# Attention by pairs of an even and an odd head: interleaved scores, normalised probabilities, values as the stationary operand

## The edit

- Groups 2p and 2p+1, even and odd heads, are a pair. Their scores are issued as one piece into two banks, an even head and an odd one in turn; TensorE waits for both banks first. The masks become one wide matmul for each bank (the two halves of `neg_bf` change places for that).
- A new VectorE step `rec` makes the reciprocal, one gap behind `max` in its list. Twelve new GpSimd steps per layer, `pn`, multiply `prob` by it, 128x512 each. The transposes `pt` wait for `pn`.
- `pv` has one entry for each pair. The values are stationary (64 columns), the transposed probabilities move (128), and even and odd heads write partitions 0-63 and 64-127 of the bank in turn. That is already the layout of `o_A` and `o_C`: ScalarE copies it there. `ot`, `otok` and VectorE's scaling go.
- The shifts and delays that were written for attention steps go; the tiles' and the RWKV steps' places stay.

```diff
@@ -91,9 +91,10 @@

 def _attn(x, g0):
     out = []
-    for g in range(6):
-        out += [(g0 + 2 * g, "sc", x, g), (g0 + 2 * g + 2, "pt", x, g), (g0 + 2 * g + 3, "pv", x, g)]
-    return out + [(g0 + 7, "ot", x, 0), (g0 + 15, "ot", x, 1)]
+    for p in range(3):
+        out += [(g0 + 4 * p, "sc", x, 2 * p), (g0 + 4 * p, "sc", x, 2 * p + 1)]
+        out += [(g0 + 4 * p + 3, "pt", x, 2 * p), (g0 + 4 * p + 3, "pt", x, 2 * p + 1), (g0 + 4 * p + 4, "pv", x, p)]
...
-    ("nrt", "y"): 0.5, ("nss", "k"): -1, ("ot", "A", 1): 1, ("ot", "C", 1): 0.5, ("pt", "C", 1): 1, ("pv", "A", 0): 1,
-    ("pv", "C", 1): 1, ("pv", "C", 5): 0.5, ("rs", 0, 0, 0): 1, ("rs", 0, 0, 1): 1, ("rs", 0, 1, 0): 1.5,
+    ("nrt", "y"): 0.5, ("nss", "k"): -1, 
+    ("rs", 0, 0, 0): 1, ("rs", 0, 0, 1): 1, ("rs", 0, 1, 0): 1.5,
...
-    ("act", "ghi", "B"): 1, ("act", "ghi", "C"): 1, ("act", "icl", 1): 1, ("act", "pt", "A", 4): -2,
-    ("act", "pt", "A", 5): -1, ("act", "qt", "Ak", 0): -1, ("dve", "bmul", "bB0"): -1, ("dve", "bmul", "bC1"): 1,
+    ("act", "ghi", "B"): 1, ("act", "ghi", "C"): 1, ("act", "icl", 1): 1, 
+    ("act", "qt", "Ak", 0): -1, ("dve", "bmul", "bB0"): -1, ("dve", "bmul", "bC1"): 1,
...
-    on_act = ("vec", "dec", "icl", "nrt", "vt", "qt", "sc", "pt", "ot", "w1", "w2", "bt", "cp", "cy", "cen")
+    on_act = ("vec", "dec", "icl", "nrt", "vt", "qt", "sc", "pt", "pv", "w1", "w2", "bt", "cp", "cy", "cen")
...
+                if w[1] == "sc" and eng == "dve":
+                    out += [(n + 1, "rec") + w[2:]]
...
-POOL_ORDER = [(0, k) for k in ("zero", "cx", "rnk", "arr", "rk", "kt", "lm1", "lm2", "states", "rny", "addC0", "addC1")]
+POOL_ORDER = [(0, k) for k in ("zero", "cx", "rnk", "arr", "rk", "kt", "pn A 0", "pn A 1", "pn A 2", "pn A 3", "lm1", "pn A 4", "pn A 5",
+                               "pn C 0", "pn C 1", "lm2", "pn C 2", "pn C 3", "pn C 4", "pn C 5", "states", "rny", "addC0", "addC1")]
...
-LINKS = dict(dve=95, pool=1)
+LINKS = dict(dve=83, pool=1)
...
-    c[:, C_NEG:C_NEG + P] = np.where(k <= q, 0, -1e30)
-    c[:, C_NEG + P:C_NEG + 2 * P] = np.where(k > q, 0, -1e30)
+    c[:, C_NEG:C_NEG + P] = np.where(k > q, 0, -1e30)
+    c[:, C_NEG + P:C_NEG + 2 * P] = np.where(k <= q, 0, -1e30)
...
         v_c, roped, rswap, kdup = sb("v_c", 256), sb("roped", 1024), sb("rswap", 512), sb("kdup", 512)
-        prob, pT, otok = sb("prob", 1024), sb("pT", 1024), sb("otok", 512)
+        prob, pT = sb("prob", 1024), sb("pT", 1024)
         S = [None, q_tr[:, 0:512], q_tr[:, 512:1024], k_tr[:, 0:512]]
...
-                    if l >= 0 and i >= 4:
-                        e, m = release(WORK[i - 4][1:])
-                        pe.wait_ge(done[e], at(e, *m))
-                    elif l >= 0:
-                        e, m = release([v for v in WORK if WIDX[v[1:]] % 4 == i][-1][1:])
-                        pe.wait_ge(done[e], at(e, *m, back=True))
+                    if kind == "sc" and a[1] % 2:
+                        return
+                    for i4 in (i, i + 1) if kind == "sc" else (i,):
+                        if l >= 0 and i4 >= 4:
+                            e, m = release(WORK[i4 - 4][1:])
+                            pe.wait_ge(done[e], at(e, *m))
+                        elif l >= 0:
+                            e, m = release([v for v in WORK if WIDX[v[1:]] % 4 == i4][-1][1:])
+                            pe.wait_ge(done[e], at(e, *m, back=True))
                     if kind == "nxt":
                         t, h = a
...
                     elif kind == "sc":
-                        t, hs = heads_of(a[1])
+                        x_, t = a[0], heads_of(a[1])[0]
                         keys = P * (t + 1)
                         pe.wait_ge(bf_ready, 2)
-                        pe.wait_ge(act_done, at("act", "qt", a[0] + "k", 1))
-                        for i2, h in enumerate(hs):
-                            p0, j = 64 * (h % 2), h // 2
-                            kj = j if a[0] == "A" else h // 4
-                            mm(b[:, i2 * keys:(i2 + 1) * keys], q_tr[p0:p0 + 64, j * SEQ + t * P:j * SEQ + (t + 1) * P],
-                               k_tr[p0:p0 + 64, kj * SEQ:kj * SEQ + keys], start=(i2 == 0), stop=False, skip_group_check=True)
-                        for i2, h in enumerate(hs):
-                            if t == 1 and a[0] == "C":
-                                mm(b[:, i2 * keys:i2 * keys + P], id_bf[:, :], neg_bf[:, P:2 * P], start=False, stop=False, skip_group_check=True)
-                            last = mm(b[:, (i2 + 1) * keys - P:(i2 + 1) * keys], id_bf[:, :], neg_bf[:, 0:P], start=False,
-                                      stop=(i2 == len(hs) - 1), skip_group_check=True)
+                        pe.wait_ge(act_done, at("act", "qt", x_ + "k", 1))
+                        pair = (b, wb[(i + 1) % 4])
+                        evens, odds = heads_of(a[1])[1], heads_of(a[1] + 1)[1]
+                        for i2, h_pair in enumerate(zip(evens, odds)):
+                            for bank, h in zip(pair, h_pair):
+                                p0, j = 64 * (h % 2), h // 2
+                                kj = j if x_ == "A" else h // 4
+                                mm(bank[:, i2 * keys:(i2 + 1) * keys], q_tr[p0:p0 + 64, j * SEQ + t * P:j * SEQ + (t + 1) * P],
+                                   k_tr[p0:p0 + 64, kj * SEQ:kj * SEQ + keys], start=(i2 == 0), stop=False, skip_group_check=True)
+                        n2 = len(evens)
+                        for bank in pair:
+                            if t == 1 and x_ == "C":
+                                o, m2 = bank[:, :], neg_bf[:, :].unsqueeze(1).to_broadcast([P, n2, 2 * P])
+                            else:
+                                o = bank[:, :].rearrange("p (n k) -> p n k", n=n2)[:, :, keys - P:keys]
+                                m2 = neg_bf[:, P:2 * P].unsqueeze(1).to_broadcast([P, n2, P])
+                            mm(o, id_bf[:, :], m2, start=False, stop=True, skip_group_check=True).then_inc(pe_done, 1)
+                        return
                     elif kind == "pt":
-                        pe.wait_ge(act_done, at("act", "exp", *a))
+                        pe.wait_ge(pool_done, at("pool", f"pn {a[0]} {a[1]}"))
                         for q in range(4):
                             o = (a[1] % 2) * 512 + q * P
                             last = tr(b[:, q * P:(q + 1) * P], prob[:, o:o + P], ident)
                     elif kind == "pv":
-                        t, hs = heads_of(a[1])
-                        pe.wait_ge(act_done, at("act", "pt", *a))
-                        pe.wait_ge(act_done, at("act", *(("Av",) if a[0] == "A" else ("vc",))))
-                        for i2, h in enumerate(hs):
+                        x_, p_ = a
+                        t, hs = heads_of(2 * p_)
+                        pe.wait_ge(act_done, at("act", "pt", x_, 2 * p_ + 1))
+                        pe.wait_ge(act_done, at("act", *(("Av",) if x_ == "A" else ("vc",))))
+                        for i2, h0 in enumerate(hs):
                             for kb in range(t + 1):
-                                o = (a[1] % 2) * 512 + (i2 * (t + 1) + kb) * P
-                                v = v_a[:, kb * W5 + h * HD:kb * W5 + (h + 1) * HD] if a[0] == "A" else \
-                                    v_c[:, kb * P + (h // 4) * HD:kb * P + (h // 4 + 1) * HD]
-                                last = mm(b[:, i2 * HD:(i2 + 1) * HD], pT[:, o:o + P], v, start=(kb == 0), stop=(kb == t))
-                    elif kind == "ot":
-                        pe.wait_ge(dve_done, at("dve", "pv", a[0], 1 if a[1] == 0 else 5))
-                        for j in range(4):
-                            last = tr(b[:, j * P:(j + 1) * P], otok[:, j * P:(j + 1) * P], ident)
+                                for par in range(2):
+                                    h, o = h0 + par, par * 512 + (i2 * (t + 1) + kb) * P
+                                    v = v_a[:, kb * W5 + h * HD:kb * W5 + (h + 1) * HD] if x_ == "A" else \
+                                        v_c[:, kb * P + (h // 4) * HD:kb * P + (h // 4 + 1) * HD]
+                                    last = mm(b[64 * par:64 * par + 64, i2 * P:(i2 + 1) * P], v, pT[:, o:o + P],
+                                              start=(kb == 0), stop=(kb == t))
                     elif kind == "rs":
...
                         act.wait_ge(dve_done, at("dve", "max", x_, g))
+                        if g >= 2 or x_ == "C":
+                            act.wait_ge(dve_done, at("dve", "rec", *((x_, g - 2) if g >= 2 else ("A", g + 4))))
+                            act.wait_ge(pe_done, at("pe", "pt", *((x_, g - 2) if g >= 2 else ("A", g + 4))))
                         if x_ == "C":
                             A(esk[:, o4:o4 + len(hs)], esk[:, o4:o4 + len(hs)], ACT.Exp)
...
-                            act.wait_ge(dve_done, at("dve", "pv", x_, g - 2))
```

(38 more changed lines are left out.)

9 lines of the change are left out of this document (5 added, 4 removed), and 2 rows, old and new, of the table SHIFT.

## What the kernel has to compute

```
h = x @ w_in                                   # cut into q,k,v,z for A and C; r,k,v,lora,z for B; three gates
A: softmax(q k^T / 8, causal) v                # 8 heads of 64; one block of 256 keys, so plain causal attention
B: RWKV-7 time mixing                          # 8 heads of 64, delta-rule state, token shift, group norm
C: softmax with a sink, window 128, 2 kv heads # 8 query heads of 64
merged = sum_i sigmoid(g_i) * ((o_i * silu(z_i)) @ w_branch_i)
x = layer_norm(ALPHA * x + merged @ w_out)
```

## Baseline

| | us |
|---|---|
| median of 3 runs | 763.04 |
| lowest and highest run | 760.86 and 763.62 |
| profiled execution: span, the only time shown for it | 761.6 |
| TensorE busy in it | 730.1 (96%) |
| VectorE, ScalarE, GpSimd busy | 474.2, 340.4, 86.8 |
| the two lines that make `w_lo` and `w_hi` | 216.9 on VectorE, 174.7 on ScalarE |

### Profiler output for the unedited kernel

One profiled execution on the slowest core, in us unless ns is written; L12 is line 12 of the kernel. 1 busy time (PEld: TensorE's weight loads), 2 busy tenths in 40 slices (PEclk: granted clock), 3 DMA queues, 4 the chain that ended last, 5 costly groups with the idle time before them and its releaser, 6 DMA issues.

```text
span 761.6 us, 13286 instructions
## 1 busy us (share of the span) xinstructions
PE 730.1 (96%) x5194; PEld 631.2 (83%) x5194; DVE 474.2 (62%) x711; ACT 340.4 (45%) x569; POOL 86.8 (11%) x46
## 2 busy tenths in 40 slices
PE   5999989999999999999889998999999999999994
PEld 4999878988889889788669987899888998897883
DVE  3757967856553543776776679487465544347766
ACT  4477333456344423545334653434644433354450
POOL 4004301001000000310310132010000000005000
PEclk9999999999999999999989999999999999999998
DMA  8564432463233333446625452434433324234651
GB/s 279 181 186 121 131 111 67 149 161 110 83 93 103 94 101 113 136 146 233 192 85 179 150 167 83 139 112 118 121 109 92 92 68 139 83 113 137 219 168 56
DMA packets 66385, 99.43 MB, mean 131 GB/s; under 512 B 16826, under 2 KB 21396, under 8 KB 66324
## 3 DMA queue, kind: packets, MB, share of 16 engines
q1 hardware_dynamic: 66324, 98.59, 42.9%
HBM read 96.74 MB, written 1.84 MB: 129 GB/s over the span
## 4 chain that ended last, share of the span: by engine, by line
PE 87%; DVE 8%; ACT 1%; DMA 1%; issue 1%; POOL 0%; SPq 0%; POOLq 0%; DVEq 0%; ACTq 0%
PE pb L710 15%; PE pb L712 14%; PE pb L711 14%; PE pb L701 6%; PE pb L703 6%; PE pb L702 6%; PE wb L640 5%; PE wb L585 4%; PE wb L606 3%; DVE w_lo L934 2%; PE wb L620 2%; PE wb L596 1%; PE wb L657 1%; PE wb L650 1%; PE wb L544 1%; DVE xres L1179 1%
## 5 line engine op out<-in xcount | busy, mean ns | idle before, releaser
L934 DVE TENSOR_TENSOR w_lo<-raw,w_hi 128x1024 fp32r<-128x1024 f32 x168 | 216.9, 1306 | 105.7 <-ACT w_hi L768 104.4
L768 ACT ACTIVATE w_hi<-raw 128x1024 fp32r<-128x1024 f32 x168 | 174.7, 1046 | 166.0 <-PE pb L712 112.9
L710 PE MATMUL pb<-w_hi,xt_hi 128*128 128x512 f32 (+1 forms) x416 | 168.8, 406 | 3.8 <-POOL w_lo L1272 2.9
L712 PE MATMUL pb<-w_hi,xt_lo 128*128 128x512 f32 (+1 forms) x416 | 161.7, 389 | 0.0
L711 PE MATMUL pb<-w_lo,xt_hi 128*128 128x512 f32 (+1 forms) x416 | 161.5, 388 | 0.0
L701 PE MATMUL pb<-xt_hi,w_hi 128*128 128x256 f32 x400 | 117.2, 293 | 0.0
L703 PE MATMUL pb<-xt_hi,w_lo 128*128 128x256 f32 x400 | 114.5, 286 | 0.0
L702 PE MATMUL pb<-xt_lo,w_hi 128*128 128x256 f32 x400 | 114.5, 286 | 0.0
L710 PEld LDWEIGHTS pb<-w_hi,xt_hi 128*128 128x128 f32 x416 | 80.2, 193 | 22.4 <-ACT xt_hi L778 4.4
L712 PEld LDWEIGHTS pb<-w_hi,xt_lo 128*128 128x128 f32 x416 | 79.9, 192 | 16.6
L711 PEld LDWEIGHTS pb<-w_lo,xt_hi 128*128 128x128 f32 x416 | 80.4, 193 | 13.9
(11 more groups left out here) (213 smaller groups left out, 989.5 us busy)
## 6 DMA issues: line engine op xcount, KB each, us to landing
raw<-in_w_in SPq DMA_DIRECT2D x132, 512.0 KB, 3.8
raw<-in_w_out SPq DMA_DIRECT2D x16, 512.0 KB, 4.5
raw<-in_w_branch_a SPq DMA_DIRECT2D x8, 512.0 KB, 3.5
raw<-in_w_branch_c SPq DMA_DIRECT2D x8, 512.0 KB, 3.5
raw<-in_w_branch_b SPq DMA_DIRECT2D x8, 512.0 KB, 4.7
xres<-in_x SPq DMA_DIRECT2D x2, 512.0 KB, 4.9
raw<-in_w_in SPq DMA_DIRECT2D x4, 256.0 KB, 3.9
gate<-in_ln_g SPq DMA_DIRECT2D x2, 512.0 KB, 5.3
```

Source lines behind the costliest of these rows:

```text
L710: mm(o, ah, hi[:, cs], start=(first and kk == 0), stop=False)
L712: last = mm(o, al, hi[:, cs], start=False, stop=(final and kk == kn - 1))
L768: return A(w_hi[:, slot(n)], raw[:, rslot(n)], ACT.Copy).then_inc(act_done, 1)
L934: return tt(w_lo[:, slot(n)], raw[:, rslot(n)], w_hi[:, slot(n)].bitcast(f32), ALU.subtract).then_inc(dve_done, 1)
```

## Forecast, written ahead of the run

TensorE's issued work was taken as the bound (busy 730.1 of 761.6 us). 761.6 less 26.2 saved plus 18.8 of new waits gave 754.2; with 1.4 for the median, 755.6, said as 755.5 us; range 743 to 771.

## On the chip

The kernel now needs 1.5% less time.

| | before | after |
|---|---|---|
| median of 4 runs each, us | 763.29 | 751.07 |
| lowest to highest, us | 760.86 to 763.62 | 750.57 to 751.77 |
| profiled execution: span, mean granted clock of TensorE | 761.6, 0.981 | 748.8, 0.978 |

The ratio is 0.9846, with a 95% interval of 0.9827 to 0.9865: faster by 1.5%. The forecast was 755.5 us, the range 743 to 771.

What follows compares the result with a forecast made beforehand.

Steps and rivals of the forecast that it cites:

- scores: Attention scores on TensorE: even and odd heads in alternating row halves run side by side, saving 6.6 us per layer.
- values: Probabilities times values on TensorE: a pair alternating column halves takes 1.0 us, saving 4.1 us per layer.
- first pair of scores: First attention scores of a layer: needing two banks, they also wait for VectorE's second `bon` step, 1.3 us.
- gap 28: Last two RWKV fills there take banks of scores just issued, so each waits for an exp: 0.7 us per layer.
- pair A4/A5: Third pair of attention A: TensorE waits for VectorE's late maxima and reciprocals, then two `pn`: 3.4 us per layer.
- w1: Fills in gap 38 that need the inverses: TensorE waits for their loads, 1.6 us per layer.
- pair C0/C1: First pair of attention C: reciprocals stand behind more exps and two `w_lo`, then two `pn`: 1.7 us per layer.
- gap 42: At pair C2/C3, fills again take the banks of scores just issued: a wait of 0.7 us per layer.
- Rival 2: One packing, scores or values, does nothing: 765 us, no change; chance 0.17.
- the lock: VectorE steps with two SBUF inputs stand still while GpSimd works; `w_lo` stretched past 2 us beside `pn`.
- Rival 1: The waits mostly vanish (`pn` shorter, exps earlier), only the first two stay: 741 us; chance 0.12.
- Rival 3: Slower: GpSimd becomes a serial link, two more pairs per layer wait and the clock dips: 776 us; chance 0.20.

## Looking back

### Why the prediction was nearly right

The sum again, with what each term measured. TensorE's starts are read at the full clock, layer 1 where not said otherwise, in us per layer:

| term | predicted | measured |
|---|---|---|
| scores | 6.6 | 6.4: pairs 1.09 and 1.07 |
| values | 4.1 | 4.0: pairs 1.02 |
| `otok` transposes | 1.4 | 1.75 by the same starts |
| transposes of `prob` | 1.0 | 1.1: pairs 0.79 to 0.97 |
| masks | 0 | within 0.5 |
| **saved** | **13.1** | **13.2** |
| first pair of scores | 1.3 | 1.4 |
| gap 28 | 0.7 | 0.87 |
| pair A4/A5 | 3.4 | 0.64 |
| `w1` | 1.6 | 0.6, in layer 2 1.5 |
| pair C0/C1 | 1.7 | 1.5: 2.47 for 0.97 |
| gap 42 | 0.7 | 0.8 |
| **waits** | **9.4** | **5.8 and 6.7** |

761.6 - 26.4 + 12.5 = 747.7. The clock comes on top: (1 - 0.978) x 748.8 - (1 - 0.981) x 761.6 = up to 2.0 us more are lost to the lower level than before. 749.7 against a span of 748.8. The sum of the prediction had no term for the clock.

- **TensorE's work** was right to 0.1 us per layer in the sum and to 0.35 in each term, from the nearest rows alone, and the overlap of both packings is shown by the runs that take it away. Rival 2, one packing does nothing, is out. The ground given for it was partly wrong, though: I took the alternation from matmul to matmul for the cause. Runs of two overlapped without it, and runs of four lost only part.
- **Pair A4/A5** is the term that failed, 3.4 us for 0.64, and it is 5.5 of the 6.3 us by which the waits were overstated. I had let VectorE reach the maxima "where it does now", at 146.4. It reached them at 143.4: in the kernel before a maximum (136.08), a reciprocal and an `otok` product (142.12 and 142.32) stood ahead of them on VectorE, and now they don't, and VectorE was already 1.3 us earlier at its `roped` steps (127.71 for 129.05); I kept the time of the earlier trace rows and not the queue that made it. I took GpSimd's two products at 1.75 us each, and they took 2.16 together here. And the lock held less: `sub 2` was to be 3.6 us late; two of its steps grew, from 0.22 us to 1.02 and 1.09, and it ended at 151.2 as before. The timeline of VectorE and GpSimd:

```profile
143.44 0.69 DVE L1068 TENSOR_REDUCE mx<-wb 128x2 f32<-128x512 f32 x1
...
146.43 0.36 DVE L1088 RECIPROCAL rec<-den 128x2 f32<-128x2 f32 x2
146.83 1.02 DVE L1105 TENSOR_TENSOR tmp<-tmp 128x55 f32<-128x55 f32 x1
147.88 1.09 DVE L1108 TENSOR_TENSOR tmp<-tmp 128x55 f32<-128x55 f32 x1
```

```profile
146.74 2.16 POOL L1291 TENSOR_TENSOR prob<-prob,rec 128x512 f32<-128x512 f32 x2 [14.74 <-DVE rec L1088]
```

- **`pn`** took 1.27 us in the mean, where the row of a 128x512 product said 1.75 and the Trainium skill ("GPSIMD Engine Reference", § 3.1) gave an estimate of 1.1. The estimate was the nearer. The product of the row read two full tensors, this one reads one and a broadcast column; whether that is the reason was not tried.
- **`w1`** came out near, 1.6 us for 0.6 and 1.5, and that is luck. The prediction had the inverses land at 167.0, because `sub 2` was to slip by 3.6, and TensorE come at 165.4. The inverses didn't slip: the loads of `TT` were issued till 161.22, so with the 1.8 of the earlier trace rows they land at about 163, and TensorE, which had waited less at A4/A5, came at 162.15. Both ends of the term were some 3 to 4 us late, and the errors cancelled. The 0.9 more of layer 2 is the slower issue of the loads of `T` shown above.

```profile
157.34 3.88 SPq L479 DMA_DIRECT2D TT<-inverses  x8
```

```profile
162.75 2.05 PE L653 MATMUL wb<-T,LM 64*64 64x64 f32 x32 [0.60 <-issue]
```

- **C0/C1 and the two gaps** behaved as walked. For C0/C1 the reason was right in one half: the reciprocals did stand behind two `w_lo`, and that order, not GpSimd's speed, was the wait, as its removal showed.
- **Rival 1** (waits mostly vanish, 741) described half of what happened. The best kernel here, with three more edits, is still 3.5 us above its 741.
- **Rival 3** had its mechanism in the expectation that the clock dips behind new pauses. It did once, at `w1` of layer 2, for up to 3.4 us, and at the first scores of layer 1 a fall that the kernel before had is gone (the earlier trace rows had 0.83, now 1.00). "A clock dip near 150 us" didn't come in the changed kernel.

The forecast was too high by 4.4 us, and the range held it. Against the profiled span the sum was 5.4 us too high, 754.2 for 748.8: the waits were 6.3 too large, and the clock, for which there was no term, took up to 2.0 of that back.
